# A group's x loaded twice: bfloat16 by a casting load ahead of float32

**Profiler page.** One profiled execution on the slowest core, in us unless ns is written; L12 is line 12 of the kernel. 1 busy time (PEld: TensorE's weight loads), 2 busy tenths in 40 slices (PEclk: granted clock), 3 DMA queues, 4 the chain that ended last, 5 costly groups with the idle time before them and its releaser, 6 DMA issues.

```text
span 3543.2 us, 54553 instructions; the slowest of 8 cores (3523.6 to 3543.2 us)
## 1 busy us (share of the span) xinstructions
PE 3123.9 (88%) x19104; PEld 1468.0 (41%) x19104; DVE 1462.3 (41%) x2637; ACT 1078.4 (30%) x1832; POOL 707.5 (20%) x916
## 2 busy tenths in 40 slices
PE   7999779769999987799889998888799999768996
PEld 3444334324444443344444443333344444323443
DVE  2118445551142168641231275445411511877213
ACT  2114233341131156421221233334311311673112
POOL 2022212210110133400210222222102102233011
PEclk9999789879999988899999998888899999988998
DMA  7543543524434423334545425445344343231441
GB/s 140 100 72 48 125 113 74 131 85 78 72 54 80 72 34 58 62 54 72 103 115 99 78 42 131 130 121 119 69 72 72 60 74 64 48 58 33 73 72 55
DMA packets 106955, 284.59 MB, mean 80 GB/s; under 512 B 16320, under 2 KB 16960, under 8 KB 106432
## 3 DMA queue, kind: packets, MB, share of 16 engines
q0 software_dynamic: 53280, 191.13, 32.9%
q1 hardware_dynamic: 53408, 89.98, 8.1%
HBM read 427.51 MB, written 44.65 MB: 133 GB/s over the span
## 4 chain that ended last, share of the span: by engine, by line
PE 80%; issue 5%; ACT 5%; DMA 5%; DVE 4%; POOL 1%; SPq 0%; DVEq 0%; ACTq 0%; POOLq 0%
PE ps L716 80%; DMA s_regC<-sret 3%; DVE s_xa L751 2%; ACT s_regC L745 1%; ACT s_fp L745 1%; DMA ret_s<-s_regC 1%; ACT s_xb L745 1%; ACT L745 1%; ACT s_regA L745 1%; DVE s_regC L756 1%; DMA s_xa<-xT 1%; ACT s_regB L745 1%; PE ps L726 1%; DVE s_fp L1564 0%; DVE s_regB L756 0%
## 5 line engine op out<-in xcount | busy, mean ns | idle before, releaser
L716 PE MATMUL ps<-s_xb,s_wb 128*128 128x512 bf16 (+1 forms) x10944 | 1736.4, 316 | 152.9 <-ACT s_xb L745 92.1
L716 PEld LDWEIGHTS ps<-s_xb,s_wb 128*128 128x128 bf16 x10944 | 819.6, 98 | 1057.3 <-issue 225.6
L156 POOL DMA_DIRECT2D s_wb<-wts x370 | 202.7, 548 | 1962.2 <-PE ps L716 1812.5
L745 ACT ACTIVATE s_sa<-ps 128x512 bf16<-128x512 f32 (+2 forms) x376 | 218.8, 582 | 1009.8 <-PE ps L716 1009.5
L716 PE MATMUL ps<-s_regB,s_wb 128*128 128x32 bf16 (+1 forms) x3856 | 509.8, 283 | 7.6 <-DVE s_regB L756 2.9
L716 PE MATMUL ps<-s_regA,s_wb 128*128 128x512 bf16 x1928 | 449.3, 381 | 43.7 <-DVE s_regA L751 38.8
L716 PEld LDWEIGHTS ps<-s_regB,s_wb 128*128 128x128 bf16 x3856 | 251.2, 98 | 269.9 <-issue 38.0
L751 DVE TENSOR_TENSOR s_regB<-ps,s_sa 128x512 bf16<-128x512 f32 (+2 forms) x200 | 131.3, 657 | 554.6 <-PE ps L716 537.3
L751 DVE TENSOR_TENSOR s_regA<-ps,s_sa 128x512 bf16<-128x512 f32 x176 | 121.7, 691 | 449.0 <-PE ps L716 436.5
L745 ACT ACTIVATE s_zq<-s_xa 128x512 bf16<-128x512 f32 x192 | 120.8, 629 | 593.4 <-DVE s_xa L756 478.2
L716 PEld LDWEIGHTS ps<-s_regA,s_wb 128*128 128x128 bf16 x1928 | 181.0, 98 | 250.3 <-issue 53.6
(11 more groups left out here) (115 smaller groups left out, 2137.1 us busy)
## 6 DMA issues: line engine op xcount, KB each, us to landing
s_wb<-wts POOLq DMA_DIRECT2D x354, 512.0 KB, 5.5
s_regC<-sret SPq DMA_DIRECT2D x128, 256.0 KB, 4.4
ret_s<-s_regC SPq DMA_DIRECT2D x128, 256.0 KB, 2.5
s_xa<-xT SPq DMA_DIRECT2D x32, 256.0 KB, 9.9
yT<-s_regA SPq DMA_DIRECT2D x16, 256.0 KB, 3.9
yT<-s_regB SPq DMA_DIRECT2D x16, 256.0 KB, 2.4
s_wb<-wts POOLq DMA_DIRECT2D x8, 416.0 KB, 5.5
s_regC<-rot SPq DMA_DIRECT2D x2, 1056.0 KB, 6.2
```

The source lines that it names most:

```text
L156: self.prog[eng].append(("o", lambda e, o=out, i=in_: e.dma_start(out=o, in_=i), d.h, 16))
L716: ins = e.matmul(out, l, r, start=(start and i == 0), stop=(stop and i == n - 1))
L745: return e.activation(out=out, in_=in_, func=func, **kw)
```

**Timings so far.**

| what | before |
|---|---|
| time, median of 3 runs | 3554.15 us (3545.17 to 3554.62) |
| the profiled execution: time; span of its slowest core | 3544.75 us; 3543.2 us |
| spans of the eight cores | 3523.6 to 3543.2 us |
| busy: PE, DVE, ACT, POOL | 3123.9, 1462.3, 1078.4, 707.5 us |
| share of PE in the chain that ended last | 80% |
| q0 software_dynamic (casting loads): packets, MB, share of 16 engines | 53280, 191.13, 32.9% |
| q1 hardware_dynamic (other loads and stores): packets, MB, share | 53408, 89.98, 8.1% |
| load of one x chunk (256 KB): median from issue to landing | 9.9 us |

**Reference program.**

```python
def layer_norm(x, g, b):
    xf = x.astype(jnp.float32)
    mu = jnp.mean(xf, -1, keepdims=True)
    var = jnp.mean(jnp.square(xf - mu), -1, keepdims=True)
    return ((xf - mu) * lax.rsqrt(var + LN_EPS) * g + b).astype(x.dtype)

def swiglu(x, w_in, w_out):
    g, u = jnp.split(x @ w_in, 2, axis=-1)
    return (jax.nn.silu(g) * u) @ w_out
...
    for layer in range(DEPTH):          # DEPTH 2: layer 0 retention, layer 1 RG-LRU
        x = layer_norm(ALPHA * x + 0.5 * swiglu(x, ffn1_w_in[layer], ffn1_w_out[layer]), ...)
...                                     # m = retention mixer or RG-LRU mixer of x
        x = layer_norm(ALPHA * x + m, ln_g[layer, 1], ln_b[layer, 1])
        x = layer_norm(ALPHA * x + 0.5 * swiglu(x, ffn2_w_in[layer], ffn2_w_out[layer]), ...)
    return x, ...
```

**Change tried.** x is loaded a second time, straight into `xb`, by a casting load on GpSimd's queue (`loadxb`). At the end of a group it is spawned as soon as the last up projections of the thread have been issued, whose reading of `xb` it waits for. At the start thread 0's comes after the first weight tile and thread 1's after the fifth. The float32 loads no longer cast; at the start all of them, and those of the tables, wait for `gate`. The final layer norm leaves its results in `xa` and stores them from there, so the next float32 x into `xa` waits for that store.

```diff
         def init():
-            yield ths[0].xb0[6]
+            yield gate["ev"]
+            ptab_b.r["gate"] = gate["tok"]
+            ctab_b.r["gate"] = gate["tok"]
             yield Dma("sync", ptab_t[:], ptab_d[:, :], ptab_b, True, 100)
...
         def loader():
             for i in range(NG * NIT):
                 if i == 1:
-                    yield ths[0].xb0[3]
-                if i == 2:
-                    yield ths[0].xb0[5]
+                    yield from loadxb(ths[0], 0, ths[0].xb, ths[0].xbS)
+                if i == 5:
+                    yield from loadxb(ths[1], 0, ths[1].xb, ths[1].xbS)
...
+        def loadxb(th, g, exb, exbS):
+
+            ci, c0 = th.ci, th.c0
+            o = xcols(g, ci)
+            for kc in range(KC):
+                yield Dma("pool", xb_t[:, kc, c0:c0 + CN], xT_d[:, kc, o:o + CN], xb_b[ci][kc], True, 192)
+                exb[kc].on = True
+            if th.samp:
+                o = xcols(g, 2)
+                yield Dma("pool", xb_t[:, :, PG:T], xT_d[:, :, o:o + SCOL], xb_b[2], True, 96)
+                exbS.on = True
+
         def loadx(th, g, kc, exb, exa):
...
-            if g == 0 and ci == 1:
+            if g == 0:
                 yield gate["ev"]
                 xa_b[ci][kc].r["gate"] = gate["tok"]
             yield Dma("sync", xs, xT_d[:, kc, o:o + CN], xa_b[ci][kc], True, 256)
-            if kc % 2:
-                yield cp("pool", xb_t[:, kc, c0:c0 + CN], xs, (xa_b[ci][kc],), (xb_b[ci][kc],))
-            else:
-                yield act(xb_t[:, kc, c0:c0 + CN], xs, AF.Copy, (xa_b[ci][kc],), (xb_b[ci][kc],))
-            exb[kc].on = True
             yield ts("dve", xs, xs, ALPHA, None, MUL, None, (xa_b[ci][kc],), (xa_b[ci][kc],))
...
         def ln_tail(...):
-            yt, yb = y
-            yield act(yt[:, kc, :], yt[:, kc, :], AF.Identity, (yb[kc], ptab_b), (yb[kc],), bias=lb, scale=lg)
+            yield act(z, z, AF.Identity, (zb, ptab_b), (zb,), bias=lb, scale=lg)
             o = xcols(g, ci)
-            yield Dma("sync", yT_d[:, kc, o:o + CN], yt[:, kc, :], yb[kc], False, 256, True)
+            yield Dma("sync", yT_d[:, kc, o:o + CN], z, zb, False, 256, True)
             if g + 1 < NG:
                 yield from loadx(th, g + 1, kc, exb, exa)
...
         def ln(...):
             def apply(kc):
                 yield tt("dve", zs[kc], zs[kc], vv, MUL, (zb[kc], fb), (zb[kc],))
-                if final:
-                    yield tt("dve", y[0][:, kc, :], zs[kc], S, ADD, (zb[kc], fb), (y[1][kc],))
-                else:
-                    yield tt("dve", zs[kc], zs[kc], S, ADD, (zb[kc], fb), (zb[kc],))
+                yield tt("dve", zs[kc], zs[kc], S, ADD, (zb[kc], fb), (zb[kc],))
...
         def begin_ln(th, idx, final, g, need):
...
+            if final and g + 1 < NG:
+                sc.spawn(loadxb(th, g + 1, exb, exbS), -0.5)
             sc.spawn(ln(th, idx, final, g, zc, need, exb, exa), 0)
```

More of the change, by code:

```diff
@@ L869, in loadxS @@
             yield Dma("sync", xs, xT_d[:, :, o:o + SCOL], xa_b[2], True, 128)
-            yield act(xb_t[:, :, PG:T], xs, AF.Copy, (xa_b[2],), (xb_b[2],))
-            exb.on = True
             yield ts("dve", xs, xs, ALPHA, None, MUL, None, (xa_b[2],), (xa_b[2],))
@@ L936, in out_pass, with ln_tail @@
                 sc.spawn(evacS(itS, half, zcS, th.xaS), -1)
-        def ln_tail(th, kc, idx, final, g, y, exb, exa):
+        def ln_tail(th, kc, idx, final, g, exb, exa):
             ci, c0 = th.ci, th.c0
@@ L986, in ln @@
             PS.put(p)
-            y = None
-            if final:
[L989 to L993, removed]
             left = [KC]
@@ L1004, in apply @@
                     FP.put(fp)
-                yield from ln_tail(th, kc, idx, final, g, y, exb, exa)
+                yield from ln_tail(th, kc, idx, final, g, exb, exa)
             for kc in range(KC):
@@ L1031, in lnS @@
             if final:
-                yield lambda: hasattr_y(th)
-                yt, yb = th.yS
-                yield tt("pool", yt, tS_t[:], Bt, ADD, (tS_b, ptab_b), (yb,))
+                yield tt("pool", z, tS_t[:], Bt, ADD, (tS_b, ptab_b), (zb,))
                 o = xcols(g, 2)
-                yield Dma("sync", yT_d[:, :, o:o + SCOL], yt, yb, False, 128, True)
-                th.yS = None
+                yield Dma("sync", yT_d[:, :, o:o + SCOL], z, zb, False, 128, True)
                 if g + 1 < NG:
@@ L1045, in lnS @@
             exa.on = True
-        def hasattr_y(th):
-            return th.yS is not None
-        ths[1].yS = None
         def begin_ln(th, idx, final, g, need):
```

**Forecast.** The prediction took TensorE to bound the kernel: 23 us won between the groups and 4 us at the start make 27 us, less 1 us for reordering, so 3554 - 26 = 3528 us, between 3512 and 3545 us.

**Effect.** The edit saved 0.69% of the run time.

| what | before | after |
|---|---|---|
| time, median of 7 runs each | 3551.8 us | 3526.13 us |
| ratio of the runs, with its 95% interval | | 0.9931 (0.991 to 0.9953) |
| profiled execution: time; span of the slowest core | 3544.75; 3543.2 us | 3540.29; 3538.8 us |
| median span of cores 0 to 3; of cores 4 to 7 | 3533.0; 3533.3 us | 3493.8; 3523.1 us |
| median over eight cores, TensorE's last matmul to the end | 34.1 us | 24.9 us |

What follows compares the result with a forecast made beforehand.

Steps and rivals of the forecast that it cites:

- the prediction's largest term: Between the groups: early bfloat16 x lets thread 0's up projections fill TensorE's standstill, winning nearly all of 23 us.
- The final layer norm keeps its length: At the kernel's end: the final layer norm was taken as unchanged, with no gain or loss counted.
- The start was forecast to win 4 us: At the start: TensorE begins 7 us earlier, but float32 loads then crowd the weights; 4 us kept as gain.
- the 14 us forecast: At the start: TensorE begins at about 14 us, after an estimated 9.5 us of transfers plus issue and latency.
- the price of the float32 loads crowding the others: At the start: float32 loads crowd the weights, so only 4 us of the 7 us earlier beginning are kept.
- thread 0 running eight weight tiles ahead: At the start: thread 0 stops after eight tiles unless thread 1's x is there, which had already cost 0.88 us.
- The scheduler's reordering was charged with 1 us of loss: Behind the changed places: the scheduler reorders everything that follows, charged as 1 us against the 27 us won.
- The strongest way to a slower time: Second group's new order leaves more TensorE gaps, or start loads starve it: 40 us lost, 3567 us; slower had 0.06.

**Why the prediction was right, and which of its terms were wrong.**

The time fell by 25.7 us to 3526.13 us (ratio 0.9931), where 3528 us were forecast. The main cause is that TensorE no longer waits for x between the two groups. Between the eleventh and the thirteenth layer norm, with the same matmuls in between, the kernel before took 271.8 us and the changed one 249.9 us on cores at an even clock: 21.9 us, which is what TensorE lost there before: 19.6 us of idle time, and about 2.5 us more because the granted clock was at its lower level (1.2 GHz) for some 5 us of work behind it (medians of the cores). With the results kept in place but x loaded as before, this stretch took 272.0 us and TensorE stood still for 19 us; with the early load as well, and the start put back, it took 249.9 us. So it is the early load that wins them, and the prediction's largest term (23 us between the groups) was right in size and in mechanism.

**"The final layer norm keeps its length" was wrong.** The stretch from the last matmul to the end fell from 34.1 to 24.9 us. In the kernel before, VectorE waited six times, 10.5 us in total, for a store of the same layer norm to land before it wrote the next pair of results. Nothing in the data asked for that: the second group's stores counted up the semaphores of the first group's, and a wait for the first group's stores asks for the count as it stands at that moment. When the kernel before got separate semaphores in the second group, and nothing else, the stretch fell to 22.4 us and the kernel took 0.9963 of its time (0.994 to 0.9986). The change removed these waits as a side effect, since the results no longer use the region. The waits stood in the trace of before: the prediction looked at TensorE there, which has no work left, and took the stretch for fixed. The 2.5 us between 24.9 and 22.4 us are in the DRAIN with which GpSimd ends and for which the end of the program waits: it took 7.51 us in the changed kernel and in every kernel with the early load between the groups, and 4.98 us in the kernel before, in the one with separate semaphores and in the one with in-place results alone. Why it takes longer stays open.

**The start was forecast to win 4 us and lost 5.6 us up to the first layer norm (256.5 to 262.1 us).** TensorE began about 4 us earlier (17.1 us by the median of the cores instead of the 14 us forecast, from 21.4 us). The step that failed is the price of the float32 loads crowding the others, put at 3 us, with thread 0 running eight weight tiles ahead meanwhile. What they crowd is not the weights but thread 1's x, and thread 0 had five tiles only: the sixth tile's load is queued behind thread 1's x and landed at 53.74 us. These are the times of core 0. The float32 loads are issued from 24 us on, when the casting loads of thread 1 are still queued, and delay them: from 32 to 38 us the two kinds of loads moved as many packets each (523 and 521). So the eighth chunk landed at 42.43 us, and TensorE, through with five weight tiles at 36 us, stood still for 6.62 us and then took 6.47 us for 16 matmuls, largely at the lower clock (granted 0.58 from 40 to 50 us, 1.00 from 20 to 30 us). The start is what limits here because all of its loads are wanted at once; the DMA engines' share is at 1.03 and more in every window of 10 us from 10 to 60 us. With the float32 loads held back until the eleventh FFN tile, the same chunk landed at 36.76 us, the standstill was 0.98 us and the first norm came at 254.1 us, 8 us earlier than in the changed kernel and 2.4 us earlier than before. The Trainium skill says in "DMA: Bandwidth & Descriptors", section "Issuing engines are not separate DMA queues", that transfers issued by different engines end up on the same 16 DMA engines and interleave there; the trace agrees, with 13.4 us for thread 1's eight chunks beside the float32 loads and 7.7 us without them.

**The scheduler's reordering was charged with 1 us of loss; no loss shows, and the order that comes with the new start gave time.** Outside the three stretches (up to the first layer norm, from the eleventh to the thirteenth, and after the last matmul) the changed kernel spent 2953.3 us, and 2963.2 us with the old start put back, both on cores at an even clock. The kernel before with separate semaphores alone spent 2962.4 us there, so what the early load reorders behind the group's end neither cost nor gave anything that shows. So the new start loses 6 us early and has more than that back later, and putting the old start back gained nothing in the whole (ratio 0.9907 against 0.9898, intervals overlapping). Which of the many moved instructions does it stays open.

**The strongest way to a slower time (40 us lost to new gaps in the second group or to a starved start) did not come.** The start lost 5.6 us. The order behind the group's end opened no new gaps: with an even clock the stretches of the second group take what they took before (407.9 us before and 405.3 us in the changed kernel in its retention block).

**Why the sum came out at the forecast.** On a chip whose cores all had a clock of 0.93, the changed kernel took 3504.81 us against 3541.49 us, ratio 0.9898 (0.9881 to 0.9914): about 36 us. The three terms make 21.9 + 9.2 - 5.6 = 25.5 us. By the median core the gain on that chip was 30.0 us (3523.6 to 3493.6 us), so some 4.5 us lie in the stretches between; the other 6 us are that the slowest core lay nearer to the median one. On the chip of the forecast, cores 0 to 3 gained 39 us (3533.0 to 3493.8 us), but cores 4 to 7 had a lower granted clock in the changed kernel's profile (0.918 to 0.926) and 29 us more than the others, and the slowest core sets the time. That the forecast 26 us were met to 0.3 us is luck. They are made of one term that was right, one loss that was taken for a gain, one gain that was not seen, and a clock that took back what the sum had left out. That the clock fell because TensorE idles less is possible but not shown: in the profile of the other chip the same kernel kept 0.932 to 0.935 on every core, and on the first chip the kernel before had a granted clock of 0.81 too, on cores 4 and 5 for 98 us of busy TensorE in its profile (130 to 213 us on cores 4 to 7 in the changed kernel's).

**What to carry to other kernels.**

Look at the waits of every engine in a tail where TensorE has finished: a wait for a transfer of the very step that is being computed is often one for a shared count and not for data, and separate semaphores remove it. A load that only waits for its own buffer's last readers can go out long before the step that needs it, and then fills a gap between two rounds completely; at a start where all DMA engines are full, hold back the loads that are not wanted yet, since here they moved packet for packet with the needed ones. When a forecast meets the time, still compare it stretch by stretch: here three of its terms were off and cancelled.

**What the runs showed of the hardware that was not expected.**

- Casting loads and float32 loads move packet for packet, whatever the size. From 32 to 38 us of the changed kernel, on core 0, both queues were full, and they moved as many packets each, though those of the float32 loads were twice as large (queue, packets, MB, share of the 16 engines), as turns of one packet each would have it:

```profile
q0 software_dynamic: 521, 0.47, 54.4%
q1 hardware_dynamic: 523, 0.95, 53.8%
```

  So the queue with the smaller packets moves less. From 42 to 46 us, with the samples' casting load in q0 (32 tokens, 1024 packets that leave 64 bytes each), the bytes differ by more than ten times:

```profile
q1 hardware_dynamic: 600, 1.09, 90.0%
q0 software_dynamic: 606, 0.08, 30.4%
```

  A packet of that load took about 26 ns of an engine with the float32 loads beside it and without them, but its packets were spread over 11.5 us (38.08 to 49.57 us) and, with the float32 loads held back, over 3.6 us (33.35 to 36.94 us).
- The granted clock of a busy TensorE. On cores 4 to 7 of the first chip it was below its upper level (2.4 GHz) for part of windows in which TensorE had not been idle for over 100 us (0.92 to 0.96 on core 6 from 1760 to 1820 us), while cores 0 to 3 had 1.00 in the same stretch of the program. The records give 0.81 there, for 21.9 to 26.6 us between the eleventh and thirteenth norm; with the same matmuls this costs 4.1 us (254.0 against 249.9 us).
- GpSimd's DRAIN at the end of the program. It took 4.98 us on every core of the three kernels without the early load, and 7.51 or 7.52 us on every core of the four with it, whether 387 or 404 loads had been issued on GpSimd's queue (370 without). The program ends 0.23 us after it.
